# Even-layer convolution on 8 phases of 16 channels, its rows sent through memory

## The edit

The convolution works on 8 phases of 16 channels in 32 blocks: 5 matmuls of 64 columns a block. The positions of a tile are ordered accordingly in x and the output. `hb` is written to memory by 8 transfers and read back by 8 into `hsh`; the convolution's output is written to memory by one and read back by 8 into `bs`. VectorE takes the sums out of PSUM with scale and bias (`dve_rows`, after the next tile's norm) and applies the layer norm's gain and bias; ScalarE applies one Silu per 8 blocks. The gates of the next tile (`dve_hg`, `act_sig`) stand between the parts of the layer norm. The taps are now 1280 numbers a partition instead of 576, and `phase_bf` is loaded instead of written. In the odd layer two kinds of ScalarE operations are split in two. The core of the diff:

```diff
-    def shuffle(self, sp, dst, src, sg, key, js=LOW):
-
-        for j in js:
-            for ph in range(4):
-                sp.dma_start(out=dst[32 * ph:32 * ph + 32, j::4, :],
-                             in_=src[32 * j:32 * j + 32, :, ph * 128:ph * 128 + 128]).then_inc(sg.up(key, 16), 16)
+    def load_h(self, sp, i):
+
+        dst = self.hsh[:].rearrange("p b n t -> p b (n t)")
+        sp.wait_ge(self.hb_out.s, self.hb_out[i])
+        for h in range(PH):
+            sp.dma_start(out=dst[16 * h:16 * h + 16, :, 16:80], in_=self.hb_d[i][h].rearrange("c j (f n) -> c (j f) n", f=4)).then_inc(self.hsh_in.up(i, 16), 16)
+
+    def store_h(self, sp, i):
+
+        for j in range(8):
+            sp.dma_start(out=self.hb_d[i][:, :, j, :].rearrange("h c n -> c h n"),
+                         in_=self.hb[16 * j:16 * j + 16].rearrange("c h f n -> c h (f n)")).then_inc(self.hb_out.up(i, 16), 16)
+
+    def load_b(self, sp, i):
+
+        src = self.bsh_d[i].rearrange("(h c) (j f) n -> j c h (f n)", h=PH, j=8)
+        sp.wait_ge(self.bsh_out.s, self.bsh_out[i])
+        for j in range(8):
+            sp.dma_start(out=self.bs[16 * j:16 * j + 16].rearrange("c h f n -> c h (f n)"), in_=src[j]).then_inc(self.bs_in.up(i, 16), 16)
...
-        sp.dma_start(out=self.cw4[:], in_=d["conv_w"]).then_inc(C.up("all", 16), 16)
-        sp.dma_start(out=self.mask32[:], in_=d["c_mask32"]).then_inc(C.up("all", 16), 16)
+        sp.dma_start(out=self.cw8[:], in_=d["conv_w"]).then_inc(C.up("all", 16), 16)
+        sp.dma_start(out=self.mask16[:], in_=d["c_mask16"]).then_inc(C.up("all", 16), 16)
+        sp.dma_start(out=self.cvv[:], in_=d["conv_v"]).then_inc(C.up("all", 16), 16)
...
-                sp.wait_ge(A.s, A["silu", i - 1, 15])
-                self.unshuffle(sp, self.bs, self.bsh, self.bs_in, i - 1, (0, 1) if i == 1 else LOW)
+                sp.wait_ge(A.s, A["silu", i - 1, NB - 1])
+                sp.dma_start(out=self.bsh_d[i - 1], in_=self.bsh[:]).then_inc(self.bsh_out.up(i - 1, 16), 16)
             if i < NT:
                 sp.wait_ge(V.s, V["hg", i, 3])
+                self.store_h(sp, i)
+            if i > 0:
+                if i == 1:
+                    sp.wait_ge(P.s, P[("mrms",)])
+                    sp.wait_ge(self.memn_out.s, self.memn_out["all"])
+                self.load_b(sp, i - 1)
+            if i < NT:
                 if i > 0:
                     sp.wait_ge(P.s, P["cv", i - 1, 3])
                     sp.wait_ge(G.s, G["halo", i - 1])
-                else:
-                    sp.wait_ge(G.s, G["halo0"])
-                self.shuffle(sp, self.hsh[:].rearrange("p b n t -> p b (n t)")[:, :, 32:160], self.hb, self.hsh_in, i, (0, 1) if i == 0 else LOW)
+                self.load_h(sp, i)
...
-        g.tensor_tensor(*self.taps(2)).then_inc(G.up(("conv", 2)))
-        g.wait_ge(V.s, V["hg", 0, 3])
-        g.wait_ge(G.s, G["halo0"])
-        self.shuffle(g, self.hsh[:].rearrange("p b n t -> p b (n t)")[:, :, 32:160], self.hb, self.hshb_in, 0, (2, 3))
+        for b in (2, 16):
+            g.tensor_tensor(*self.taps(b)).then_inc(G.up(("conv", b)))
+        g.dma_start(out=self.phase_bf[:], in_=d["c_phase"]).then_inc(self.phase_in.up("all", 16), 16)
...
-            if i == 1:
-                g.wait_ge(A.s, A["silu", 0, 15])
-                g.wait_ge(P.s, P[("mrms",)])
-                self.unshuffle(g, self.bs, self.bsh, self.bsb_in, 0, (2, 3))
...
-                g.wait_ge(A.s, A["ev", "cv", i, k])
-                g.tensor_copy(self.y16[:, 4 * k:4 * k + 4, :], self.ysh[:, 4 * k:4 * k + 4, :]).then_inc(G.up(("y16", i, k)))
+                g.wait_ge(V.s, V["ev", "cv", i, k])
+                g.tensor_copy(self.y16[:, 8 * k:8 * k + 8, :], self.ysh[:, 8 * k:8 * k + 8, :]).then_inc(G.up(("y16", i, k)))
...
-        return (self.conv[:, b].rearrange("p m s c -> p (m s) c"), self.cw4[:, 36 * b:36 * b + 36].unsqueeze(2).to_broadcast([128, 36, 32]),
-                self.mask32[:].unsqueeze(1).to_broadcast([128, 36, 32]), ALU.mult)
+        if b < 16:
+            dst = self.conv[:, 2 * b:2 * b + 2].rearrange("p b m s c -> p (b m s) c")
+        else:
+            dst = self.convl[(b - 16) // 2][:, 8 * (b % 2):8 * (b % 2) + 8].rearrange("p b s c -> p (b s) c")
+        return (dst, self.cw8[:, 64 * b:64 * b + 64].unsqueeze(2).to_broadcast([128, 64, 16]),
+                self.mask16[:].unsqueeze(1).to_broadcast([128, 64, 16]), ALU.mult)
+
+    def tap(self, b, m):
+
+        w = self.conv[:, b, m] if m < 4 else self.convl[b // 16][:, b % 16]
+        return w.rearrange("p s c -> p (s c)")
...
         for k in range(4):
-            pb = self.open(pe, ("cv", i, k), "a")
-            for j in range(4):
-                b = 4 * k + j
-                for m in range(9):
-                    n = pe.matmul(pb[:, j * 128:(j + 1) * 128], self.conv[:, b, m].rearrange("p s c -> p (s c)"), hs[:, b, 32 - 4 * m:160 - 4 * m],
-                                  start=m == 0, stop=m == 8)
+            pb = self.open(pe, ("cv", i, k), "v")
+            for j in range(8):
+                b = 8 * k + j
+                for m in range(5):
+                    n = pe.matmul(pb[:, j * 64:(j + 1) * 64], self.tap(b, m), hs[:, b, 16 - 4 * m:80 - 4 * m], start=m == 0, stop=m == 4)
...
-            for b in range(16):
-                if b % 4 == 0:
+            for b in range(NB):
+                if (nm, i, b) == ("lnm", 0, 0):
+                    pe.wait_ge(self.phase_in.s, self.phase_in["all"])
+                if b % 8 == 0:
                     if nm == "lnm":
-                        pe.wait_ge(G.s, G["y16", i, b // 4])
+                        pe.wait_ge(G.s, G["y16", i, b // 8])
                     else:
-                        pe.wait_ge(A.s, A["ysq", i, b // 4])
-                n = pe.matmul(pb[:, 0:128], self.phase_bf[:], src[:, b, :], start=b == 0, stop=b == 15)
+                        pe.wait_ge(A.s, A["ysq", i, b // 8])
+                n = pe.matmul(pb[:, 0:64], self.phase_bf[:], src[:, b, :], start=b == 0, stop=b == NB - 1)
...
-                self.group(pe, (nm, i, dc), rd, lambda kc: self.l1_wo[:, kc, o + dc * 128:o + (dc + 1) * 128], lambda kc: self.gy[i][:, :, kc, :], 4,
+                self.group(pe, (nm, i, dc), rd, lambda kc: self.l1_wo[:, kc, o + dc * 128:o + (dc + 1) * 128], lambda kc: self.gy[i][:, :, kc, :].rearrange("p f (z n) -> p z f n", z=2), 4,
...
-    def act_ln(self, a, i):
-        self.act_lnr(a, i)
-        for k in range(4):
-            self.act_swish(a, i, k)
-
     def act_swish(self, a, i, k):
         V, A = self.V, self.A
         a.wait_ge(V.s, V["lnz", i, k])
-        for j in range(4):
-            b = 4 * k + j
-            a.activation(self.bsh[:, 4 * j + k, :], self.ysh[:, b, :], AF.Silu, bias=self.gv[:, G_LB + b:G_LB + b + 1],
-                         scale=self.gv[:, G_LG + b:G_LG + b + 1]).then_inc(A.up(("silu", i, b)))
+        a.activation(self.bsh[:, 8 * k:8 * k + 8, :], self.ysh[:, 8 * k:8 * k + 8, :], AF.Silu).then_inc(A.up(("silu", i, 8 * k + 7)))
...
     def act_even(self, a, i):
         P, V, A, G = self.P, self.V, self.A, self.G
         self.act_sig(a, i, 0)
         self.act_kv(a, i, "a")
-        if i == 1:
-            self.act_sig(a, i, 1)
+        self.act_sig(a, i, 1)
         if i > 0:
-            self.act_ln(a, i - 1)
-        for fc in range(2 if i == 1 else 1, 4):
-            self.act_sig(a, i, fc)
+            self.act_lnr(a, i - 1)
+            self.act_swish(a, i - 1, 0)
+        self.act_sig(a, i, 2)
+        if i > 0:
+            self.act_swish(a, i - 1, 1)
+        self.act_sig(a, i, 3)
+        if i > 0:
+            for k in range(2, 4):
+                self.act_swish(a, i - 1, k)
         for tb in range(4):
             a.wait_ge(P.s, P["av", i, tb])
             if tb == 0 and i > 0:
-                a.wait_ge(A.s, A["silu", i - 1, 15])
+                a.wait_ge(A.s, A["silu", i - 1, NB - 1])
...
-        a.wait_ge(V.s, V["vn", i, 3])
         for k in range(4):
-            a.wait_ge(P.s, P["cv", i, k])
-            pb = self.bank_of(("cv", i, k))
-            for j in range(4):
-                b = 4 * k + j
-                a.activation(self.ysh[:, b, :], pb[:, j * 128:(j + 1) * 128], AF.Identity, bias=self.gv[:, G_CB + b:G_CB + b + 1],
-                             scale=0.5).then_inc(A.up(("ev", "cv", i, k)))
-            a.wait_ge(A.s, A["ev", "cv", i, k])
-            a.activation(self.ysq[:, 4 * k:4 * k + 4, :], self.ysh[:, 4 * k:4 * k + 4, :], AF.Square).then_inc(A.up(("ysq", i, k)))
+            a.wait_ge(V.s, V["ev", "cv", i, k])
+            a.activation(self.ysq[:, 8 * k:8 * k + 8, :], self.ysh[:, 8 * k:8 * k + 8, :], AF.Square).then_inc(A.up(("ysq", i, k)))
...
             a.wait_ge(P.s, P["u", i, cc])
-            a.activation(self.u16[:, :, cc, :].rearrange("p f (x i) -> p f x i", x=8),
```

(137 more changed lines are left out.)

## What the kernel has to compute

```python
def conformer_conv(a, g, conv_w, conv_b, ln_g, ln_b):      # a, g: (batch, 4096, 512)
    h = a * jax.nn.sigmoid(g)
    h = lax.conv_general_dilated(                          # depthwise, causal, 31 taps
        h, conv_w[:, None, :].astype(h.dtype), window_strides=(1,),
        padding=[(CONV_WIDTH - 1, 0)], dimension_numbers=('NWC', 'WIO', 'NWC'),
        feature_group_count=B_WIDTH) + conv_b
    h = layernorm(h, ln_g, ln_b)                           # over the 512 channels
    return jax.nn.silu(h)

# even layer
proj = rmsnorm(x, e_norm) @ e_w_in
a_u, a_v, b_a, b_g = jnp.split(proj, [512, 1024, 1536], axis=-1)
out_a = gmlp_spatial_gate(gelu(a_u), gelu(a_v), e_gmlp_w, e_gmlp_b)
out_b = conformer_conv(b_a, b_g, ...)
x = x + jnp.concatenate([out_a, out_b], axis=-1) @ e_w_out
```

## Where the time went without the edit

| | |
|---|---|
| time, median of 3 (lowest, highest) | 3197.85 us (3197.39, 3202.14) |
| the profiled execution's own time | 3199.81 us |
| its span on the slowest of the 8 cores | 3198.0 us (all: 3182.6 to 3198.0) |
| granted TensorE clock, mean of a core | 0.991 to 0.993 |
| TensorE (PE) matmuls busy | 3099.1 us, 97%, 17404 instructions |
| VectorE (DVE) busy | 1384.6 us, 43% |
| ScalarE (ACT) busy | 1156.0 us, 36% |
| GpSimd (POOL) busy | 406.0 us, 13% |
| 0 to 550 us of the span (the even tiles): PE / DVE / ACT busy | 511.3 / 304.5 / 314.9 us |
| 550 to 1700 us | 1134.3 / 443.2 / 362.2 us |
| 1700 to 2010 us (the odd layer) | 278.5 / 230.9 / 116.5 us |
| 2010 to 3198 us | 1175.1 / 406.1 / 362.3 us |

### Profiler output for the unedited kernel

One profiled execution on the slowest core, in us unless ns is written; L12 is line 12 of the kernel. 1 busy time (PEld: TensorE's weight loads), 2 busy tenths in 40 slices (PEclk: granted clock), 3 DMA queues, 4 the chain that ended last, 5 costly groups with the idle time before them and its releaser, 6 DMA issues.

```text
span 3198.0 us, 49923 instructions; the slowest of 8 cores (3182.6 to 3198.0 us)
## 1 busy us (share of the span) xinstructions
PE 3099.1 (97%) x17404; PEld 1528.3 (48%) x17404; DVE 1384.6 (43%) x2390; ACT 1156.0 (36%) x2267; POOL 406.0 (13%) x437
## 2 busy tenths in 40 slices
PE   7899999999999999999999898999999999999998
PEld 3455665444444444444444554444444444444446
DVE  7744445787323223222223987666323223223222
ACT  4555666555222222321321335555222212321311
POOL 3111110000111111211210111100011111211210
PEclk9999999999999999999999999999999999999999
DMA  8567887754951201202124676775801101101100
GB/s 187 165 157 174 202 187 202 195 159 172 199 110 47 60 27 53 53 27 60 47 60 158 140 164 159 150 194 150 181 20 53 53 1 53 53 1 53 53 27 27
DMA packets 116802, 338.56 MB, mean 106 GB/s; under 512 B 32928, under 2 KB 47264, under 8 KB 109392
## 3 DMA queue, kind: packets, MB, share of 16 engines
q1 hardware_dynamic: 93520, 228.00, 22.8%
q0 software_dynamic: 23040, 107.36, 18.6%
HBM read 250.59 MB, written 125.63 MB: 118 GB/s over the span
## 4 chain that ended last, share of the span: by engine, by line
PE 85%; DVE 5%; DMA 4%; ACT 3%; issue 2%; SPq 2%; DVEq 0%; ACTq 0%; POOLq 0%
PE ps L776 77%; PE ps L928 2%; PE ps L1071 1%; ACT sq L1190 1%; DMA xA<-scr_res 1%; DMA gy<-gys 1%; PE ps L837 1%; PE ps L749 1%; DMA xA<-x 1%; SPq L324 1%; PE ps L987 1%; SPq L330 1%; DMA scr_res<-xC 1%; DVE xn L1555 0%; PE ps L858 0%
## 5 line engine op out<-in xcount | busy, mean ns | idle before, releaser
L776 PE MATMUL ps<-xn,wgu 128*128 128x512 bf16 x5632 | 1221.9, 379 | 0.0
L776 PEld LDWEIGHTS ps<-xn,wgu 128*128 128x128 bf16 x5632 | 550.9, 98 | 664.1
L1982 DVE TENSOR_TENSOR hid<-scr,ps 128x512 bf16<-128x512 f32 x352 | 241.9, 687 | 915.6 <-PE ps L776 582.6
L1467 ACT ACTIVATE scr<-ps 128x512 f32<-128x512 f32 x352 | 210.2, 597 | 1061.8 <-PE ps L776 1061.5
L776 PE MATMUL ps<-hid,wdn 128*128 128x512 bf16 x2640 | 572.6, 379 | 0.0
L776 PEld LDWEIGHTS ps<-hid,wdn 128*128 128x128 bf16 x2640 | 258.2, 98 | 311.0
L1564 DVE TENSOR_TENSOR xB<-xB,ps 128x512 f32<-128x512 f32 x160 | 107.9, 686 | 315.3 <-PE ps L776 311.3
L776 PE MATMUL ps<-cm,xn 128*128 128x512 bf16 x1024 | 227.5, 382 | 0.5
L776 PE MATMUL ps<-cpt,cvw 128*128 128x512 bf16 x1024 | 225.9, 379 | 1.2 <-ACT cpt L1436 1.2
L776 PE MATMUL ps<-xn,l_wi 128*128 128x512 bf16 x832 | 186.5, 382 | 9.8 <-DMA l_wi<-l_w_glu 5.6
L768 POOL TENSOR_TENSOR rstd<-rstd,sq 128x512 f32<-128x512 f32 x140 | 161.6, 1154 | 107.2 <-ACT sq L1190 99.2
(11 more groups left out here) (286 smaller groups left out, 2926.0 us busy)
## 6 DMA issues: line engine op xcount, KB each, us to landing
scr_res<-xB SPq DMA_DIRECT2D x68, 512.0 KB, 5.7
xB<-scr_res SPq DMA_DIRECT2D x52, 512.0 KB, 6.7
xA<-scr_res SPq DMA_DIRECT2D x48, 512.0 KB, 6.8
wgu<-ffn_gu POOLq DMA_DIRECT2D x22, 1024.0 KB, 15.9
xA<-x SPq DMA_DIRECT2D x32, 512.0 KB, 16.1
xB<-x SPq DMA_DIRECT2D x32, 512.0 KB, 11.3
scr_res<-xA SPq DMA_DIRECT2D x32, 512.0 KB, 2.8
scr_res<-xC POOLq DMA_DIRECT2D x32, 512.0 KB, 7.6
```

The lines of the kernel that those rows point to most:

```text
L776: i = pe.matmul(pb, lhs(k), rhs(k), start=k == 0, stop=k == n - 1)
L1467: a.activation(self.scr[:, hc % 2, :], self.bank_of(("ga", li, u, hc)), AF.Silu).then_inc(A.up(("ev", "ga", li, u, hc)))
L1982: v.tensor_tensor(self.hid[:, hc, :], self.scr[:, hc % 2, :], self.bank_of(("up", li, u, hc)), ALU.mult).then_inc(V.up(("hid", li, u, hc)))
```

## A guess before measuring

The prediction took TensorE, busy 97% of the span, as the limit in the eight even tiles; -22.6 +3 +7 +2 +2 +2 = -7 us gave near 3191, predicted as 3190 us, range 3176 to 3206.

## On the chip

Run time went up by 1.5%.

The changed kernel is slower: the ratio to the kernel before is 1.0149, 95% interval 1.013 to 1.0168, which is about 3247 us (3245.53 and 3249.03 us) against 3197.85 us. The profiled execution has a span of 3244.0 us on its slowest core (all: 3215.9 to 3244.0).

What follows compares the result with a forecast made beforehand.

Steps and rivals of the forecast that it cites:

- The step that failed: Even tiles: VectorE's four added evictions a tile follow the next norm, 5.38 us; banks come free just in time, no cost.
- The way to a slower time that it did name: Even tiles: banks and sums held by VectorE stall TensorE 3 us a tile, 24 us, giving 3215 us; chance of slower 0.20.
- What TensorE saves: Even tiles: convolution matmuls 5.6 us a tile instead of 8.4, 22.6 us off; layer norm's sums give 3 us back.
- Tile 0: Start: rows' second trip through memory adds 7 us before the first convolution, larger taps ahead of x about 2 us.
- The convolution's output through memory: Even tiles: output sent through memory should still land before the output projection asks for it; no cost.
- The last layer norm: End of the even tiles: eight more VectorE operations where VectorE paces the first scores, 2 us added.
- The odd layer: Odd layer: eight evictions a tile are each split in two; its output projection already waits for one; 2 us added.

## Looking back

### Why the prediction was wrong

The prediction said 3190 us, a little faster; the measured ratio is 1.0149 (1.013 to 1.0168), about 3247 us.

**The main cause is the work that the change gives VectorE in the even tiles: four evictions of the convolution's sums and eight operations for the layer norm's gain and bias in each.** With the evictions given back to ScalarE and gain and bias left out, the kernel took 0.9994 of the time before (0.9973 to 1.0015), 50 us less than the changed one. Leaving out gain and bias alone gave back 42 us, moving the evictions alone 18. VectorE was far from full, 292 us busy of 493 in the seven tile steps from the first spatial gate to the last, but its program has one order, and TensorE waits for what stands late in it. In a middle tile of core 1 the layer norm ended 1.6 us after the last matmul of the first projection (`av`); it ended 9 us before it in the kernel before, and 3.5 us before it without gain and bias. Silu and the projection's evictions on ScalarE come only after the norm, and TensorE stood 2.5 us without a bank of PSUM in five tiles. These waits are 12.7 us; the rest of the 50 is shorter waits, of the spatial gate and the next gates above all, the end of the last norm, and the clock.

**The step that failed** is the one that set VectorE's added work off the path. It looked only at the four evictions, took their banks to come free just in time, and counted the gain and bias only for the last norm, 2 us. It never followed the layer norm forward to Silu and to the eviction of the projection that shares its memory. In the middle tile the evictions started 1.6 us after the convolution had ended, and both parts together cost 50 us where nothing had been put. The way to a slower time that it did name, 3 us a tile for the banks, to 3215 us, is 17 us above the kernel before, a third of the 49 measured, and it didn't hold the larger part, the norm's longer chain.

**What TensorE saves: right, and sized too low.** The prediction took off 22.6 us for the convolution and gave 3 us back for the layer norm's sums. A middle tile's convolution takes 4.66 us against 8.04, 27 us in eight tiles at the full clock: 160 matmuls at 29 ns, where a row of the odd layer had suggested 35. The norm's sums take 1.86 us against 1.78, less than 1 us in all. The Trainium skill, "TensorE: Matmul & The Clock Gate", section "Back-to-back issue gap", states a floor of about 25 ns for up to 64 columns; the 29 ns lie just above it.

**Tile 0: right in kind, a little low.** Nine us were put on the second trip through memory and the larger taps. The first convolution starts at 69.6 us instead of 58.8 as a mean of the cores, 10.8 us later (from 3.6 to 14.7 us by core). With the memory trip of tile 0 taken away the kernel took 3234.5 and 3237.6 us, 11 to 15 us less. On six of the eight cores 3.1 to 4.5 us of it are GpSimd's copy held up beside VectorE, which no term held.

**The convolution's output through memory: nearly off the path.** It was said to land before the output projection asks for it. The projection waited for it 1.0 to 6.5 us in all, by core.

**The last layer norm: sized too low.** From the last spatial gate to the first value matmul of the cross-attention core 1 takes 65.9 us (569.9 to 635.8) instead of 59.3 (534.7 to 594.0), 6.6 us more where 2 were forecast; the mean of the cores is 7.6 more, and without gain and bias 2.2.

**The odd layer: about as forecast, and not in the total.** Two us were forecast for split evictions. From its first matmul to the last of its output projection it takes 302.9 us against 301.7, as a mean of the cores; all that follows the first value matmul of the cross-attention takes 2597.3 against 2597.5.

**What no term held is the clock.** On core 1 the seven tile steps from the first spatial gate to the last take 28 us more (493 against 465): 34.1 us more of TensorE idle time (49.9 against 15.8), 14.4 us more in the matmuls, at a granted clock of 0.96 (443.1 us busy against 428.6 at 0.99 in the kernel with both parts off VectorE and nearly the same instructions), less 20.6 us by which that kernel's matmuls are shorter than those before the change (449.2).

Two other reasons don't hold. The new order of gates and norm parts: put back, it left the ratio at 1.014 (1.0123 to 1.0157) and turned the waits on the projection into 25.3 us of waits on the gates. The place of the evictions in VectorE's queue: moved ahead of the next norm they left it at 1.0131 (1.0109 to 1.0153). Core 4, the slowest of the changed kernel, is 47 us longer than before and core 1 39 us; 6.6 us of core 4's are in the second cross-attention (235.5 us against 228.9). The mean of the cores there is 230.8 against 230.9, and in the kernel before core 2 took 237.9 us, so this looks like scatter between cores and not like the change. Left open: whether some 10 us of the 50 are shared by the two parts, which alone gave back 42 and 18.

### What to carry to other kernels

Before work is moved to an engine that is half busy, follow what stands behind that work in the engine's queue, through the next engine, to the bank or buffer that the busiest engine needs, and compare the end times in one tile's timeline. Here the shares of busy time looked harmless (VectorE 52% in the middle tiles before, 59% after), while in one tile of 66 us the norm's end went from 9 us ahead of the projection's end to 1.6 us behind it. Then add to the waits of TensorE what the clock may take after them.

### What the runs showed of the hardware

After a wait of 2.52 us, with dense matmuls before it, the granted clock was 0.50 for 2.8 us, the level of 1.2 GHz, and 16 matmuls took 3.35 us instead of 1.91. Not every such wait did that: at the same place of the same tile all eight cores waited 2.5 us, three of them then took 3.3 us for the 16 matmuls and five 1.91. The Trainium skill, "TensorE: Matmul & The Clock Gate", section "Part 1: The HAM clock gate", ties the clock to how busy the engine has recently been; the three slow cases agree with it, and the five fast ones show that the wait alone doesn't decide.

GpSimd's copy of 128x384 elements took 4.62 us while VectorE ran the norm's eight operations, and 0.51 to 0.66 us in the other tiles of that core. In tile 0 of the changed kernel six cores show 3.6 to 5.0 us. On core 2 it ran ahead of the norm and took 0.50 us. On core 7 it started 0.6 us after the norm (64.48 against 63.87), took 0.50 us all the same, and one of the norm's eight operations took 0.99 us instead of 0.74. With tile 0's memory trip taken away it ran ahead of that norm on core 1, and none of its eight executions there took over 0.53 us. The Trainium skill, "SBUF — State Buffer", section "SBUF: two separate sides", says that the two engines share a port pair which one of them holds for a whole instruction. The durations agree. On the slowest core the copy was held for more than one instruction: it started 1.1 us after the norm's first operation and ended 0.37 us after the last of the eight (68.01 to 72.63 against 66.88 to 72.26).
